# PEER retrieval: key rows gathered per pick, value rows gathered per token

## The edit

`uv` is split into `u` and `v`. The u rows are still gathered per pick with tokens on the partitions (4 KB rows, 8 slots, `gather_u`). The v rows are gathered per token, with that token's 128 picks on the partitions (4 KB rows, 8 slots, `gather_v`): each token tile's indices and weights are transposed (`turn`), and TensorE sums each token's rows with a 128x32 mask that has one column of weights in it, in four column strips of 32 tokens (`add_group`). Both kinds come from one in-order list on POOL, v lagging u by 128 + 24 gathers. ACT no longer builds diagonals; GELU and weights are made once per head. Queries and key scores of all tiles are computed ahead of the retrieval, `wq` streamed once for each pair of tiles, and the scores are kept in DRAM and loaded back per head; h2 is kept in DRAM too. ScalarE's program has all 64 `copy_q` and 32 `copy_scores` ahead of the first `soft_exp`. Loops over tiles and heads are unrolled.

```diff
     TOPK = 16
-    RING = 8
+    URING = 8
+    VRING = 8
     BATCH = 4
     NB = TOPK // BATCH
-    END_AT = 2
     AHEAD = 2
+    LEAD = 24
+    NWQ = 5
+    NF_ALL = NT * PH
     NF = NT // 2
     ME = 4
...
+        s_stage = [hT_flat[:, 9 * D + u * H:9 * D + (u + 1) * H] for u in range(2)]
+        keys_T = wgt[:, 0:2048].rearrange("p (m n) -> p m n", m=2 * PH)
+        gate1_row = wgt[:, 2048:3072]
+        bout_row, gain2_row, shift2_row = (wgt[:, 3584 + j * D:3584 + (j + 1) * D] for j in range(3))
+        qT = [sq_junk[:, :].bitcast(f32)[:, u * 256:(u + 1) * 256] for u in range(2)]
+        mix_tmp, h2_row = lru[:, 8192:9216], [lru[:, 9216:10240], lru[:, 10240:11264]]
...
+            def load_scores(f):
+                n = PH * (f // (2 * PH)) + f % PH
+                if f >= 4:
+                    sp.wait_ge(keys_picked, f - 3)
+                sp.wait_ge(s_stored[n % 2], 16 * (n // 2 + 1))
+                i, h = f // PH, f % PH
+                sp.dma_start(s_in[f % 4], s_dram[i * P:(i + 1) * P, h * 2 * NK:(h + 1) * 2 * NK]).then_inc(s_loaded[f % 4], 16)
...
+            for f in range(NF_ALL):
+                load_scores(f)
+                if f % PH == PH - 1 and f >= 2 * PH - 1 and f // PH + 1 < NT:
+                    load_h2(f // PH + 1)
+                if f % PH == 2 and f // PH >= 3:
+                    store_out(f // PH - 3)
+            for i in range(NT - 3, NT):
                 store_out(i)
...
-                pool.nop(nofuse=True)
-                for k in range(TOPK):
-                    if k % RING == 0:
-                        nc.gpsimd.tensor_copy(idx_stage[:, k:k + RING], eidx[:, ds(j * TOPK + k, RING)])\
-                            .then_inc(idx_staged, 1)
-                        pool.wait_ge(idx_staged, 2 * j + k // RING + 1)
-                        pool.nop(nofuse=True)
-                    if first and k == 0:
-                        pool.wait_ge(tile_staged, NT)
-                    if first and 4 <= k < RING:
-                        pool.wait_ge(x1_stored, 16 * 2 * (k - 3))
-                    pool.wait_ge(ring_free, j * TOPK + k + 1)
-                    pool.nop(nofuse=True)
-                    pool.indirect_dma_start(
-                        out=ring[k % RING], out_offset=None, in_=t_in["uv"],
-                        in_offset=bass.IndirectOffsetOnAxis(ap=idx_stage[:, k:k + 1], axis=0))\
-                        .then_inc(landed[k % RING], 16)
-            gather_head(0, first=True)
-            with pool.Fori(1, NT * PH) as j:
-                gather_head(j)
+            pool.wait_ge(bout_gated, 1)
+            for i in range(NT):
+                nc.gpsimd.tensor_tensor(xs[:, i, :], xs[:, i, :], bout_row, ALU.add).then_inc(bias_added, 1)
+            pool.wait_ge(mix_done, NT)
+            for u in range(2):
+                nc.gpsimd.memset(w_mask[u], 0.0).then_inc(mask_zeroed, 1)
+            def gather_u(s):
+                j, k = s // TOPK, s % TOPK
+                if k == 0:
+                    pool.wait_ge(picks_done, j + 1)
+                if s >= URING:
+                    pool.wait_ge(u_dotted, s - URING + 1)
+                at = (j // PH % 2) * P + (j % PH) * TOPK + k
+                pool.indirect_dma_start(
+                    out=u_slot[s % URING], out_offset=None, in_=t_in["u"],
+                    in_offset=bass.IndirectOffsetOnAxis(ap=eidx[:, at:at + 1], axis=0)).then_inc(u_landed[s % URING], 16)
+            def gather_v(n):
+                i, r = n // P, n % P
+                if r == 0:
+                    pool.wait_ge(vidx_ready, i + 1)
+                if n >= VRING:
+                    pool.wait_ge(v_used, n - VRING + 1)
+                at = (i % 2) * P + 32 * (r % 4) + r // 4
+                pool.indirect_dma_start(
+                    out=v_slot[n % VRING], out_offset=None, in_=t_in["v"],
+                    in_offset=bass.IndirectOffsetOnAxis(ap=vidx[:, at:at + 1], axis=0)).then_inc(v_landed[n % VRING], 16)
+            pool.wait_ge(x1_stored, 16 * NT)
+            pool.wait_ge(h2_ready, NT)
+            for s in range(NT * P + P + LEAD):
+                if s < NT * P:
+                    gather_u(s)
+                if s >= P + LEAD:
+                    gather_v(s - P - LEAD)
 
 
...
+            def copy_q(c):
+                act.wait_ge(q_done, c + 1)
+                if c >= 2:
+                    act.wait_ge(score_done, c - 1)
+                nc.scalar.activation(qT[c % 2], bank[c % 2][:, 0:2 * P], ACT.Copy).then_inc(q_copied, 1)
+                if c + NWQ < 2 * PH * NT // 2:
+                    act.dma_start(wq_slot[c % NWQ], t_in["wq"][(c + NWQ) % (2 * PH)]).then_inc(wq_loaded[c % NWQ], 16)
+            def copy_scores(n):
+                act.wait_ge(score_done, 2 * n + 2)
+                if n >= 2:
+                    act.wait_ge(s_stored[n % 2], 16 * (n // 2))
+                nc.scalar.activation(s_stage[n % 2], bank[2 + n % 2][:, :], ACT.Copy).then_inc(score_copied, 1)
+                act.wait_ge(score_copied, n + 1)
+                b, h = n // PH, n % PH
+                act.dma_start(s_dram[2 * b * P:2 * (b + 1) * P, h * 2 * NK:(h + 1) * 2 * NK].rearrange("(t p) n -> p t n", p=P),
+                              s_stage[n % 2].rearrange("p (t n) -> p t n", t=2)).then_inc(s_stored[n % 2], 16)
...
+            def gelu_dots(f):
+                u = f % 2
+                act.wait_ge(u_dotted, TOPK * (f + 1))
+                nc.scalar.activation(gact[:, u * TOPK:(u + 1) * TOPK], dots[:, u * TOPK:(u + 1) * TOPK],
+                                     ACT.Gelu_apprx_tanh).then_inc(gelu_done, 1)
...
+            def fill_mask(i):
+                act.wait_ge(turned, i + 1)
+                if i < 2:
+                    act.wait_ge(mask_zeroed, i + 1)
+                nc.scalar.activation(w_mask[i % 2].rearrange("p (j n) -> p j n", j=4)[:, :, 0::33],
+                                     bank[3][:, 0:P].rearrange("p (j n) -> p j n", j=4), ACT.Copy).then_inc(mask_ready, 1)
 
             def copy_acc(i):
-                act.wait_ge(acc_done, i + 1)
-                act.wait_ge(out_stored, 16 * (i + 1))
-                act.nop(nofuse=True)
+                act.wait_ge(v_used, P * (i + 1))
+                if i == 0:
+                    act.wait_ge(h2_ready, NT)
+                else:
+                    act.wait_ge(out_stored, 16 * i)
...
+            NQ = 2 * PH * NT // 2
+            for c in range(NQ):
+                copy_q(c)
+                if c % 2 == 1 and c >= 3:
+                    copy_scores(c // 2 - 1)
+            copy_scores(NQ // 2 - 1)
             for f in range(AHEAD):
                 soft_exp(f)
...
-                nc.vector.tensor_copy(s_sb[:, :, :].rearrange("p a n -> p (a n)"), bank[6][:, 0:2 * NK])\
-                    .then_inc(score_copied, 1)
-                dve.drain()
+                dve.wait_ge(s_loaded[f % 4], 16 * (f // 4 + 1))
                 for p in range(2):
...
+            def dot_batch(f, b):
+                i = f // PH
+                if f % PH == 0 and b == 0:
+                    dve.wait_ge(h2_cur_loaded[i % 2], 16 * (i // 2 + 1))
                 for k in range(b * BATCH, (b + 1) * BATCH):
-                    dve.wait_ge(landed[k % RING], 16 * (TOPK // RING * j + k // RING + 1))
-                    last = STT(dot_junk[:, k % 2, :], ring[k % RING][:, 0:D], 1.0, h2_cur, ALU.mult, ALU.mult,
-                               accum_out=dots[:, k:k + 1])
-                    if k % BATCH == BATCH - 1:
-                        last.then_inc(dots_done, 1)
+                    s = TOPK * f + k
+                    dve.wait_ge(u_landed[s % URING], 16 * (s // URING + 1))
+                    STT(dot_junk[k % 2], u_slot[s % URING], 1.0, h2_cur[i % 2], ALU.mult, ALU.mult,
+                        accum_out=dots[:, (f % 2) * TOPK + k:(f % 2) * TOPK + k + 1]).then_inc(u_dotted, 1)
                     if k % 2:
                         dve.drain()
...
+            def weigh(f):
+                u, at = f % 2, (f // PH % 2) * P + (f % PH) * TOPK
+                dve.wait_ge(gelu_done, f + 1)
+                TT(w_tile[:, at:at + TOPK], gact[:, u * TOPK:(u + 1) * TOPK], gates[:, at:at + TOPK], ALU.mult).then_inc(w_ready, 1)
+            def copy_vidx(i):
+                dve.wait_ge(turned, i + 1)
+                nc.vector.tensor_copy(vidx[:, (i % 2) * P:(i % 2 + 1) * P], bank[2][:, 0:P]).then_inc(vidx_ready, 1)
...
             for f in range(AHEAD):
                 pick_keys(f)
                 pick_experts(f)
...
+            for f in range(NF_ALL + 3 * PH):
+                i, h = f // PH, f % PH
+                if f < NF_ALL:
+                    dot_batch(f, 0)
+                if 1 <= f <= NF_ALL:
+                    weigh(f - 1)
+                if h == 2 and 2 <= i < NT + 2:
+                    finish(i - 2)
+                if f < NF_ALL:
+                    dot_batch(f, 1)
+                if f + AHEAD < NF_ALL:
```

(211 more changed lines are left out.)

366 lines of the change are left out of this document (106 added, 260 removed).

## The program it belongs to

```python
SEQ = 1024; D_MODEL = 1024; PEER_HEADS = 8; N_KEYS = 128; PEER_TOPK = 16; TOKEN_BLOCK = 128

def peer_block(xb, wq, keys, u_tab, v_tab):
    T = xb.shape[0]
    q = (xb @ wq).reshape(T, PEER_HEADS, 2, PEER_HALF_DIM).astype(jnp.float32)
    s = jnp.einsum('thpd,hpkd->thpk', q, keys.astype(jnp.float32))
    sv, si = lax.top_k(s, PEER_TOPK)
    cand = (sv[:, :, 0, :, None] + sv[:, :, 1, None, :]).reshape(T, PEER_HEADS, PEER_TOPK * PEER_TOPK)
    cidx = (si[:, :, 0, :, None] * N_KEYS + si[:, :, 1, None, :]).reshape(T, PEER_HEADS, PEER_TOPK * PEER_TOPK)
    top_s, pos = lax.top_k(cand, PEER_TOPK)
    eidx = jnp.take_along_axis(cidx, pos, axis=-1)
    g = jax.nn.softmax(top_s, axis=-1)
    u = jnp.take(u_tab, eidx, axis=0)
    act = jax.nn.gelu(jnp.einsum('thkd,td->thk', u, xb).astype(jnp.float32))
    v = jnp.take(v_tab, eidx, axis=0)
    return jnp.einsum('thk,thkd->td', (g * act).astype(xb.dtype), v)

def reference(...):
    ...
        x = x + g1[:, None] * mix
        h2 = modulate(rmsnorm(x, norm2_g[layer]), sh2[:, None], sc2[:, None])
        x = x + g2[:, None] * peer(h2, peer_wq[layer], peer_keys[layer], peer_u[layer], peer_v[layer])
    return rmsnorm(x, final_g)
```

## The kernel as it stood

| what | value |
|---|---|
| measured time, median of 3 runs (range) | 4046.83 us (4043.73 to 4048.64) |
| span of the profiled execution | 4039.8 us |
| busy share of the span: PE, DVE, ACT, POOL | 82%, 57%, 29%, 30% |
| HBM traffic over the span | 289 GB/s |
| first matmul of the mixer's output projection | 931.0 us |
| first gather issued by POOL | 1028.7 us |
| spacing of gathers there that wait for nothing | 1.24 us |
| one pass of `pick_keys` on DVE, in the middle of the run | 2521.97 to 2526.0 us |

### One profiled run, no edit

How to read it: one execution, slowest core, us unless ns; L and a number is a source line. 1 busy time by engine, 2 the same in 40 slices (tenths; PEclk the granted TensorE clock), 3 DMA queues, 4 the chain that set the end, 5 groups by cost and what they waited for, 6 DMA issues and landing times.

```text
span 4039.8 us, 37582 instructions
## 1 busy us (share of the span) xinstructions
PE 3307.8 (82%) x8088; PEld 1560.1 (39%) x8088; DVE 2284.5 (57%) x5112; ACT 1154.3 (29%) x3148; POOL 1218.9 (30%) x1180
## 2 busy tenths in 40 slices
PE   6999999999887787777787777778778777777786
PEld 2444444444433333333333333333333333333332
DVE  4435540003666666656666666666666666666664
ACT  3036540000122332322232223223222323232232
POOL 1000000002344343333433344334334334444342
PEclk8999999999989898998988898889889888999888
DMA  7301011113799999989998999899989989999997
GB/s 267 117 37 38 17 39 52 37 44 125 293 369 381 361 377 364 358 349 356 378 361 351 363 379 367 343 357 377 362 343 367 370 345 360 382 361 383 354 370 300
DMA packets 173709, 1166.98 MB, mean 289 GB/s; under 512 B 23079, under 2 KB 23207, under 8 KB 40782
## 3 DMA queue, kind: packets, MB, share of 16 engines
q0 software_dynamic: 147456, 1073.81, 67.3%
q1 hardware_dynamic: 26190, 92.52, 6.2%
HBM read 1157.83 MB, written 8.42 MB: 289 GB/s over the span
## 4 chain that ended last, share of the span: by engine, by line
PE 46%; DMA 27%; DVE 12%; issue 7%; ACT 3%; POOL 2%; DVEq 1%; ACTq 1%; POOLq 0%; SPq 0%
DMA xs<-in_uv,idx_stage 25%; PE bank L1291 21%; PE bank L1107 17%; DVE lru L1003 6%; PE bank L1239 3%; DMA lru<-in_uv,idx_stage 1%; POOL xs L491 1%; PE bank L1176 1%; PE bank L1261 1%; ACT diag L673 1%; ACT wrow L667 1%; PE bank L1081 1%; ACTq L669 1%; DVE cand_rep L987 1%; DVE cand_rep L984 1%
## 5 line engine op out<-in xcount | busy, mean ns | idle before, releaser
L1291 PE MATMUL bank<-lru,diag 128*128 128x512 f32 x2048 | 1125.7, 712 | 538.2 <-ACT diag L673 538.2
L1291 PE MATMUL bank<-xs,diag 128*128 128x512 f32 x2048 | 910.2, 597 | 82.5 <-ACT diag L673 81.8
L491 POOL DMA_INDIRECT lru<-in_uv,idx_stage x512 | 564.9, 1103 | 1312.0 <-PE bank L1291 1224.3
L1003 DVE SCALAR_TENSOR_TENSOR lru<-lru,wgt 128x1024 bf16<-128x1024 f32 x512 | 617.8, 1224 | 605.2 <-DMA lru<-in_uv,idx_stage 567.8
L1291 PEld LDWEIGHTS bank<-lru,diag 128*128 128x128 f32 x2048 | 459.9, 231 | 1136.9 <-ACT diag L673 575.9
L1003 DVE SCALAR_TENSOR_TENSOR lru<-xs,wgt 128x1024 bf16<-128x1024 f32 x512 | 620.3, 1225 | 271.1 <-DMA xs<-in_uv,idx_stage 258.1
L491 POOL DMA_INDIRECT xs<-in_uv,idx_stage x512 | 562.9, 1099 | 489.7 <-PE bank L1291 396.9
L1291 PEld LDWEIGHTS bank<-xs,diag 128*128 128x128 f32 x2048 | 378.7, 190 | 572.5 <-issue 428.6
L664 ACT ACTIVATE gact<-dots 128x4 f32<-128x4 f32 x256 | 52.6, 205 | 1847.7 <-DVE lru L1003 1847.7
L1107 PE MATMUL bank<-hT,wgt 128*128 128x512 f32 (+1 forms) x1280 | 530.7, 575 | 10.8 <-ACT lru L630 4.9
L673 ACT ACTIVATE diag<-consts,wrow 128x128 f32<-128x128 f32 x1024 | 332.7, 390 | 97.0 <-PE bank L1291 61.4
(11 more groups left out here) (202 smaller groups left out, 2437.7 us busy)
## 6 DMA issues: line engine op xcount, KB each, us to landing
ybT<-in_w_mod SPq DMA_DIRECT2D x10, 2048.0 KB, 7.8
wgt<-in_w_in SPq DMA_DIRECT2D x36, 512.0 KB, 4.1
lru<-in_uv,idx_stage POOLq DMA_INDIRECT x512, 7.9
xs<-in_uv,idx_stage POOLq DMA_INDIRECT x512, 10.1
hT<-in_wq SPq DMA_DIRECT2D x10, 512.0 KB, 8.6
hT<-in_w_mod SPq DMA_DIRECT2D x2, 2048.0 KB, 18.1
xs<-in_x SPq DMA_DIRECT2D x2, 2048.0 KB, 13.3
wgt<-in_wl SPq DMA_DIRECT2D x8, 512.0 KB, 6.3
```

The source lines that it names most:

```text
L491: pool.indirect_dma_start(out=ring[k % RING], out_offset=None, in_=t_in["uv"], in_offset=bass.IndirectOffsetOnAxis(ap=idx_stage[:, k:k + 1 ...
L1003: last = STT(dot_junk[:, k % 2, :], ring[k % RING][:, 0:D], 1.0, h2_cur, ALU.mult, ALU.mult, accum_out=dots[:, k:k + 1])
L1291: last = mm(bank[c][:, :], diag[:, k % BATCH, :], ring[k % RING][:, D + c * H:D + (c + 1) * H], start=False, stop=False, skip_group_check= ...
```

## Expected

The prediction took the gathers as the bound from 1200 to 3800 us (363 GB/s, DMA engines 91.3% busy). Its terms: 4047 + 290 + 90 - 80 + 50 + 30 = 4427 us; it named 4430 us, 8 in 10 between 4280 and 4620.

## Measured

The kernel now needs 2.7% more time.

The changed kernel takes 4157.59 us (median of 4 runs, 4152.12 to 4160.38) against 4045.28 us for the kernel before (4 runs): a ratio of 1.0272, 95% interval 1.0257 to 1.0286. It is slower by 112 us. The forecast of 4430 us, range 4280 to 4620, had the direction right, and its +383 us is more than three times the +112 us measured.

What follows compares the result with a forecast made beforehand.

Steps and rivals of the forecast that it cites:

- The front: Ahead of the retrieval: queries and scores leave the gathers' shadow, about 295 us for 64 heads; steady gathering starts some 290 us later.
- The lag: First 152 gathers, u alone, paced by VectorE at 33 us per head: 315 us for bytes worth 223 us, 90 us lost.
- the tail of value gathers: End of the retrieval: 152 value gathers cost 0 to 60 us more, depending on strip overlap on TensorE; 30 us taken.
- The pace in the middle: Interleaved gathers over 54.5 heads: the freed ring gains 1.5 us per head, 80 us in all.
- This cap: POOL's 32 gathers per head at 1.10 us plus 0.3 us to issue take 45 us, limiting the gain to 1.5 us per head.
- the faster path held against the forecast: Retrieval: POOL alone paces heads at 1.24 us spacing, 39.7 us per head, no boundary stalls: 4029 us; chance of faster 0.07.
- The stalls at the tile boundaries: At each tile boundary turned indices wait for nearly all outstanding value rows, perhaps 7 us seven times: 50 us.

Runs made afterwards that it cites:

- run 152: Not a run label: "run" is a verb here; in the changed kernel the value gathers go 152 gathers behind the key gathers; 4157.59 us.

## Review

### Why the prediction was wrong in size and right in direction

The change splits the u and v rows of the retrieval, moves all queries and scores ahead of it, and lets the value gathers run 152 gathers behind the key gathers. It made the kernel slower by 112 us. The steady gathers start 293 us later, the stretches in which only one kind of row is gathered lose 79 us, and the interleaved stretch between them gives 261 us back. The main cause is the serial front: VectorE waits 219 us for ScalarE's first exponential, which stands behind 64 query copies, so that the steady gathers start at 1321.6 us instead of 1028.7. With the queries of all but the first pair of tiles moved back beside the retrieval, the kernel took 4016.6 us, 141 us less and 0.7% faster than the kernel before. Less than the 184 us of the earlier start is won: the interleaved stretch becomes 45 us longer, as it carries 18.9 MB more, `wq` loads above all, on queues that are already full.

- **The front, forecast +290 us: right in mechanism, and in its size partly by luck.** Measured +293. The order of ScalarE's program was read rightly. Queries and scores, forecast at 295 us from 4.6 us a head, took 251 us (1054 to 1305), and 17 us of copies, picks and dots that no term held came behind them. The forecast's own terms, 931 + 110 + 20 + 295 us, end at 1356 us, it named 1340 us, and that is 311 us after 1028.7 us and not 290; these slips cancel.
- **The lag, forecast +90 us for the start, where keys alone are gathered, and +30 us for the tail of value gathers: right in mechanism, a little large.** Measured +60 and +19. Key gathers alone moved 271 GB/s, as VectorE's dots and picks paced them at 31 us for 16, not 33. In the tail POOL waits for TensorE to free value slots for 44 of 243 us. With value gathers 24 behind instead of 152 the kernel took 4056.1 us, 101 us less; for that it fetched value rows at indices not transposed and summed them with the weights of the tile before, with the same number of gathers.
- **The pace in the middle, forecast -80 us with +50 us of stalls: wrong, and this is nearly the whole miss.** Measured -261 us in place of a net -30, which is 231 of the 269 us by which the forecast was off: 42.3 us a head instead of 47.05, with queues 100% busy at 403 GB/s. (The forecast counted from 46.5 us a head, and from there the gain is 230 us.) The prediction named 42.5 us as possible and then capped it at 45 us, as POOL's 32 gathers for a head at 1.10 + 0.3 us. This cap is the step that failed. The 1.10 us was the mean of a gather in the trace before. In the trace after, the mean is 1.00 us, with 0.3 us between gathers: POOL is 97% taken, (1741 + 489) / 2303 us, but with 1.28 us a gather, 41 us a head, it keeps up. A mean duration from one kernel was used as a floor. The spacing of gathers that wait for nothing, 1.24 us or 39.7 us a head, was used only for the faster path held against the forecast, and the measured 42.3 us lies between the two.
- **The stalls at the tile boundaries, forecast 50 us: wrong.** VectorE waits 18.8 us in all for the turned indices at six boundaries of the interleaved stretch. By the program POOL's first value gather of a tile stands behind a key gather that needs a dot made after the copy of the indices, so the delay can reach POOL only as a wait for that dot. These waits add up to 5.7 us, and the gather queue's share of the stretch is 100% all the same.

Why the middle got faster is, by the runs on the kernel before, the slots' holding time. There a slot of 1 MB stayed taken through a batch of four dots, GELU, diagonal and weighted add, and POOL waited for TensorE 448 of 800 us. Its waits from 2200 to 3000 us in the kernel before (us in total, times, longest us):

```profile
POOL lru L491 <- PE bank L1291: 344.3, 93, 15.0
POOL xs L491 <- PE bank L1291: 104.0, 102, 3.4
```

Now a key slot is free after its dot and a value slot after its sum, with weights made long before. When the kernel before was run with rows added as they land, all with weight 1 (the weighting left out), it took 3740.1 us, 302 us less, at 42.5 us a head, with the same 8 KB rows. Splitting the rows alone, with the slot held as before, gave 4178.9 us and 347 GB/s, though POOL's second gather for each pick added a cost of its own there. So what held the kernel before at 363 GB/s was the holding time, and not the size of the rows. That the same gives the changed kernel its pace is inferred, since the two reach nearly the same one, 42.5 and 42.3 us a head; no run lengthened the holding time in the changed kernel. With half the slots it took 5677.7 us at 263 GB/s, but there a group of four value rows is the whole ring, and so that run doesn't measure the depth alone.

The Trainium skill, "Perfetto Trace Analysis", section "Engine Utilization", says that a single active core can draw more than its 358 GB/s share of HBM and is bounded by its 16 DMA engines at about 435 GB/s. The traces agree: 363 GB/s was no limit, and 403 GB/s in the changed kernel and 401 GB/s with rows added as they land were reached. By that page the middle could have been no faster than 16.8 MB / 435 GB/s = 38.6 us a head, an estimate.

What is open: in the middle stretch POOL is 97% taken and the DMA queues are 100% busy, and no run separates which of the two ends a head at 42.3 us. The queues alone can do it: with rows added as they land, POOL was busy only 333 of 800 us, and a head took 42.5 us, with 8 KB rows, at 401 GB/s, and at 409 GB/s once the queues were 99% busy. What makes a gather take 1.0 us or more of POOL under load, and 0.94 us without, is open too.

### What to carry to other kernels

A gather loop that shows its queues 91% busy need not be at its bound: look at what the issuing engine waits for, and count how long a slot stays taken from landing to release. Work moved out of the shadow of a DMA-bound loop cost its full time here, 251 us of queries and scores; and an in-order engine that must first finish all of it (here 64 copies ahead of one exponential) delays every other engine; put only what the first iterations need ahead. For the floor of an issue cost take the spacing of instructions that wait for nothing, not a mean. Here the 42.3 us a head lay between what the floor gives, 39.7 us, and what the mean gives, 45 us.

### What the runs showed of the hardware that was not expected

- A gather of 128 rows costs POOL the same 0.94 us, plus 0.30 us to the next, for 4 KB and for 8 KB rows, if nothing holds it up. In busy stretches the means are 0.99 to 1.02 us for 4 KB rows in the changed kernel, 0.99 to 1.19 us where each pick of the kernel before was gathered as two 4 KB rows, and 1.06 to 1.11 us for 8 KB rows.
- With the queues full, gathers land 10.3 us after issue (median) in the changed kernel, and 6.0 us in the run with four and four slots at 263 GB/s. At one gather per 1.32 us the first makes, as an estimate, about 8 in flight of 16 slots.
- The four column strips overlap on TensorE. The last group of the changed kernel has ten records of 128x32 weights and 512 columns with nothing to wait for between them and takes 1.90 us; in the kernel before sixteen records with 128x128 weights took 7.13 us. The granted clock was 1.00 in both places:

```profile
4137.38 1.90 PE L1307 MATMUL bank<-lru,yT 128*32 128x512 f32 x10 [0.23 <-DMA lru<-in_v,vidx]
```

```profile
2502.23 7.13 PE L1291 MATMUL bank<-lru,diag 128*128 128x512 f32 x16 [2.96 <-ACT diag L673]
```

  The Trainium skill, "TensorE: Matmul & The Clock Gate", section "Why this matters for your kernels", has matmuls whose outputs lie in different 32-partition groups run side by side, 2.38 times as fast for three of them. Here ten records at the old pace would be 4.46 us against 1.90 us, 2.3 times; two of the ten are in one strip and run before the eight of all four strips.
- TensorE's granted clock was 0.50 of full speed, the 1.2 GHz level, between 1350 and 1500 us, when it had nothing to do, and 0.75 on average in the interleaved stretch, where it was busy 62% of the time. In the interleaved stretch it waits for value rows to land, and POOL waits for it only 67 of 2303 us. What a higher clock would give there no run measured.
